# Sub-keys multiplied into the query weights in the mixers, and scores from 512-column products

**Trace summary.** One profiled execution on the slowest core, in us unless ns is written; L12 is line 12 of the kernel. 1 busy time (PEld: TensorE's weight loads), 2 busy tenths in 40 slices (PEclk: granted clock), 3 DMA queues, 4 the chain that ended last, 5 costly groups with the idle time before them and its releaser, 6 DMA issues.

```text
span 3404.4 us, 46351 instructions
## 1 busy us (share of the span) xinstructions
PE 3273.6 (96%) x17054; PEld 2753.7 (81%) x17054; DVE 2590.0 (76%) x5319; ACT 1238.5 (36%) x2289; POOL 1564.4 (46%) x969
## 2 busy tenths in 40 slices
PE   8999899999998779999999999999999999999997
PEld 3566358777876769999898999998999999999996
DVE  0232126888887879999999898889899998888866
ACT  1232233333432653333333333333433333333333
POOL 1100000578876428888788888433233332222201
PEclk9999999999999989999999999999999999999998
DMA  9600535666666579999999999998898999999943
GB/s 395 250 21 8 211 149 192 180 178 194 165 183 184 176 278 352 343 347 358 336 348 344 356 361 357 381 356 345 353 374 342 368 371 350 358 350 350 349 160 121
DMA packets 290762, 952.91 MB, mean 280 GB/s; under 512 B 92905, under 2 KB 146281, under 8 KB 231793
## 3 DMA queue, kind: packets, MB, share of 16 engines
q1 hardware_dynamic: 154322, 513.36, 40.6%
q0 software_dynamic: 135936, 436.53, 37.2%
q10 hardware_dynamic: 288, 0.16, 0.0%
HBM read 888.70 MB, written 61.24 MB: 279 GB/s over the span
## 4 chain that ended last, share of the span: by engine, by line
PE 57%; DVE 4%; DMA 2%; issue 0%; ACT 0%; SPq 0%; DVEq 0%; ACTq 0%
PE bank L1624 29%; PE bank L1638 28%; DMA work<-in_u 2%; DVE ring L1751 1%; DVE uL L1937 1%; DVE acc L1768 0%; DVE vL L1932 0%; DVE ga L1964 0%; ACT uR L1711 0%; DVE slots L1873 0%; DMA work<-x_scratch 0%; DVE cL L1929 0%; DVE st L1897 0%; DVE slots L1894 0%; DVE slots L1912 0%
## 5 line engine op out<-in xcount | busy, mean ns | idle before, releaser
L1585 POOL DMA_INDIRECT ring<-in_uv,slots x384 | 583.3, 1519 | 799.4 <-DVE carry L1768 686.6
L161 POOL DMA_INDIRECT g_cells<-slots x384 | 703.0, 1831 | 379.2 <-DVE slots L1350 260.5
L1624 PE MATMUL bank<-hR,uR 128*128 128x384 f32 x2048 | 690.1, 337 | 19.2 <-DVE uL L1937 19.2
L1624 PE MATMUL bank<-hR,uL 128*128 128x384 f32 x2048 | 690.0, 337 | 0.0
L1624 PE MATMUL bank<-hL,uR 128*128 128x384 f32 x2048 | 688.2, 336 | 0.0
L1697 ACT ACTIVATE cR<-ga 128x384 fp32r<-128x384 f32 x256 | 134.6, 526 | 946.2 <-PE bank L1638 691.0
L1638 PE MATMUL bank<-vR,cR 128*128 128x512 f32 x1536 | 477.5, 392 | 0.7 <-DVE slots L1873 0.7
L1638 PE MATMUL bank<-vR,cL 128*128 128x512 f32 x1536 | 476.0, 391 | 0.0
L1638 PE MATMUL bank<-vL,cR 128*128 128x512 f32 x1536 | 475.7, 391 | 0.0
L1751 DVE CUSTOM_DVE_ANT_0 ring<-ring,slots 128x1024 f32<-128x1024 f32 x384 | 467.7, 1255 | 0.0
L1624 PEld LDWEIGHTS bank<-hR,uR 128*128 128x128 f32 x2048 | 386.6, 189 | 31.1 <-DVE uL L1937 21.3
(11 more groups left out here) (290 smaller groups left out, 4107.0 us busy)
## 6 DMA issues: line engine op xcount, KB each, us to landing
work<-in_u SPq DMA_DIRECT2D x256, 512.0 KB, 6.5
work<-in_v SPq DMA_DIRECT2D x256, 512.0 KB, 7.1
work<-in_w_pq SPq DMA_DIRECT2D x36, 2048.0 KB
work<-in_w_o SPq DMA_DIRECT2D x18, 2048.0 KB
g_cells<-work POOLq DMA_DIRECT2D x32, 768.0 KB, 7.3
work<-g_blocks SPq DMA_DIRECT2D x32, 768.0 KB, 13.5
work<-g_cells SPq DMA_DIRECT2D x32, 768.0 KB, 9.1
work<-in_w_mod SPq DMA_DIRECT2D x8, 2048.0 KB
```

The lines of the kernel that those rows point to most:

```text
L161: pool.indirect_dma_start(out=cells_of(g_dram, i), out_offset=bass.IndirectOffsetOnAxis(ap=slots[:, i, D + k:D + k + 1].bitcast(U32), axis=0),
L1585: pool.indirect_dma_start(out=ring[:, k % R, :], out_offset=None, in_=a["uv"], in_offset=bass.IndirectOffsetOnAxis(ap=ids[:, k // P, k % P ...
L1624: mm = pe.matmul(A[t][:, 0:CW], w[:, t, k, :], h[:, k, :], start=(k == 0 and w is uR and h is hR), stop=(k == DK - 1 and w is uL))
```

**Old kernel.**

| what | before |
|---|---|
| median of three runs | 3407.02 us |
| profiled execution, its own time | 3406.51 us |
| its span | 3404.4 us |
| TensorE busy | 3273.6 us (96%) |
| VectorE busy | 2590.0 us (76%) |
| ScalarE busy | 1238.5 us (36%) |
| GpSimd busy | 1564.4 us (46%) |
| DMA, mean over the span | 280 GB/s |

**Reference program.**

```python
def peer(h, w_pq, sub_keys, u_tab, v_tab):
    q = (hf @ w_pq).reshape(T, PEER_HEADS, 2, PEER_HALF)        # (1152, 8, 2, 128)
    s = jnp.einsum('thsd,hskd->thsk', q, sub_keys)              # 16 lists of 128 scores
    s_top, i_top = lax.top_k(s, PEER_TOPK)
    cand_s = (s_top[:, :, 0, :, None] + s_top[:, :, 1, None, :]).reshape(...)
    f_s, f_pos = lax.top_k(cand_s, PEER_TOPK)
    ids = jnp.take_along_axis(cand_i, f_pos, axis=-1)
    g = jax.nn.softmax(f_s, axis=-1)
    # then, per token: sum over its 128 experts of g * gelu(u . h) * v
```

**Patch.** In the mixers, ahead of the first projection, eight pieces of the transposed query weights (1 MB each, two buffers) are multiplied with the sub-keys in 32 blocks, evicted by ScalarE and stored to DRAM. In the middle stage the queries and `qs` go away: a group of four score lists is eight 512-column products of the tile's turned rows with the multiplied weights, and these come from DRAM in place of `w_pq`. VectorE's lists, ScalarE's spreading of their numbers and the decoding come one slot earlier.

```diff
 # mixers, SyncE
+                sp.wait_ge(m_used, 2)
+                for p in range(2):
+                    sp.dma_start(piece[p], a["w_pqT"][p, :, :].rearrange("p (l d) -> p l d", l=4)).then_inc(ml[p], 16)
+                sp.wait_ge(m_used, 3)
+                sp.dma_start(sub[:, :, :], a["sub"]).then_inc(ml[2], 16)
                 for n, (at, w) in enumerate(Z):
                     sp.dma_start(w_in[:, :, at:at + w], a["w_in"][:, :, at:at + w]).then_inc(zl[n], 16)
...
 # mixers, ScalarE, ahead of act_gelu(act, 0)
+                for b in range(4 * NPIECE):
+                    p, k = divmod(b, 4)
+                    act.wait_ge(m_used, NM + b + 1)
+                    if k == 0 and p >= 2:
+                        act.wait_ge(fold_out[p % 2], fold_first[p % 2] + p // 2 * 16)
+                    act.activation(folded[p % 2][:, k * 512:(k + 1) * 512], PS[b % 4][:, :],
+                                   ACT.Copy).then_inc(m_row, 1)
+                    if k == 3:
+                        act.wait_ge(m_row, NM + b + 1)
+                        g, half = divmod(p, 2)
+                        act.dma_start(g_dram[2][g, :, half * 2048:(half + 1) * 2048], folded[p % 2]).then_inc(
+                            fold_out[p % 2], 16)
+                        if p + 2 < NPIECE:
+                            act.dma_start(piece[p % 2], a["w_pqT"][p + 2, :, :].rearrange(
+                                "p (l d) -> p l d", l=4)).then_inc(ml[p % 2], 16)
+                for k in range(2):
+                    act.wait_ge(fold_out[k], fold_first[k] + NPIECE // 2 * 16)
...
 # mixers, TensorE, ahead of project(pe, 0, 0, first=True)
+                pe.wait_ge(ml[2], 32)
+                for p in range(NPIECE):
+                    pe.wait_ge(ml[p % 2], (p // 2 + 2) * 16)
+                    for k in range(4):
+                        b = 4 * p + k
+                        pe.wait_ge(m_row, max(NM, NM + b - 3))
+                        for l in range(4):
+                            mm = pe.matmul(PS[b % 4][:, l * NKEY:(l + 1) * NKEY], piece[p % 2][:, l, k * P:(k + 1) * P],
+                                           sub[:, 4 * (p // 2) + l, :], start=True, stop=True)
+                        mm.then_inc(m_used, 1)
+                pe.wait_ge(m_row, NM + 4 * NPIECE)
...
 # middle stage, TensorE
-                def query(i, g):
...
-                def score(i, g):
-                    ps = bank("score", i, g)
-                    pe.wait_ge(*emptied("query", i, g))
...
-                    for l in range(4):
-                        mm = pe.matmul(ps[:, l * NKEY:(l + 1) * NKEY], qs[:, g % 2, l, :], sub[:, 4 * g + l, :],
-                                       start=True, stop=True)
+                    w, ps = weights("score", i, g), bank("score", i, g)
+                    for k in range(DK):
+                        mm = pe.matmul(ps[:, :], slots[:, i, k * P:(k + 1) * P], w[:, k * 512:(k + 1) * 512],
+                                       start=(k == 0), stop=(k == DK - 1))
                     mm.then_inc(w_mm, 1)
...
                     if h == 1 and 0 <= i - 2 < NT:
-                        query(i - 2, 2)
+                        score(i - 2, 2)
...
                         if 0 <= i - 2 < NT:
-                            query(i - 2, 3)
+                            score(i - 2, 3)
...
                         if 0 <= i - 1 < NT:
-                            query(i - 1, 0)
-                            query(i - 1, 1)
                             score(i - 1, 0)
+                            score(i - 1, 1)
...
 # middle stage, ScalarE
-                    if 0 <= n - 2 * H - 1 < LAST * H:
-                        spread(*divmod(n - 2 * H - 1, H))
-                    if h == 0 and i >= 3:
-                        exps(i - 3)
+                    if 0 <= n - 2 * H < LAST * H:
+                        spread(*divmod(n - 2 * H, H))
+                    if h == 3 and 0 <= i - 2 < LAST:
+                        exps(i - 2)
...
 # middle stage, VectorE
-                    if h == 0 and i >= 3:
-                        decode(i - 3)
+                    if h == 3 and 0 <= i - 2 < LAST:
+                        decode(i - 2)
                     if h == 0 and i - 1 == LAST:
                         residual_in(LAST)
-                    if 0 <= i - 2 < LAST:
-                        lists(i - 2, h)
+                    if 0 <= n + 1 - 2 * H < LAST * H:
+                        lists(*divmod(n + 1 - 2 * H, H))
```

More of the change, by code:

```diff
@@ L127, in build @@
         g_dram = [nc.dram_tensor("g_blocks", [CB, P, NKEY, TB], F32, kind="Internal").ap(),
-                  nc.dram_tensor("g_cells", [GRID, 1], F32, kind="Internal").ap()]
+                  nc.dram_tensor("g_cells", [GRID, 1], F32, kind="Internal").ap(),
+                  nc.dram_tensor("keys_scratch", [4, P, DK * 512], F32, kind="Internal").ap()]
         gate_dram = nc.dram_tensor("gate_scratch", [2, P, D], F32, kind="Internal").ap()
@@ L211, in mixer_inputs @@
         hs = [hT[:, :, :], hT1]
+        NPIECE = 8
+        piece = [flat[:, 8192:10240], big[:, 6144:8192]]
+        piece = [x.rearrange("p (l d) -> p l d", l=4) for x in piece]
+        folded = [flat[:, b * 2048:(b + 1) * 2048] for b in range(2)]
+        sub = big[:, 8192:10240].rearrange("p (l k) -> p l k", l=HS)
+        fold_out, fold_first = [None, sem("a_fold")], (16, 0)
         zero = free[:, D:D + ZW]
@@ L218, in mixer_inputs @@
         ml = [sem(f"a_m{k}") for k in range(NM)]
+        fold_out[0] = ml[3]
         kl, zl = sem("a_kv"), [sem(f"a_in{n}") for n in range(len(Z))]
@@ L578, in number @@
         W[key] = len(W)
-        if key[0] in ("mod", "mix", "query"):
+        if key[0] in ("mod", "mix", "score"):
             WEIGHTS.append(key)
@@ L595, in middle @@
                     number("use2", 2 * n)
[L596 to L601, removed]
+        if h == 0 and 0 <= i - 1 < NT:
+            number("mix", i - 1, 0)
+            number("mix", i - 1, 1)
         if h == 1 and 0 <= i - 2 < NT:
-            number("query", i - 2, 2)
+            number("score", i - 2, 2)
         if h == 2:
-            if 0 <= i - 2 < NT:
-                number("score", i - 2, 2)
             if 0 <= i - 1 < NT:
@@ L610, in middle @@
             if 0 <= i - 2 < NT:
-                number("query", i - 2, 3)
+                number("score", i - 2, 3)
         if h == 3:
-            if 0 <= i - 2 < NT:
-                number("score", i - 2, 3)
             if i - 2 in STILES:
@@ L618, in middle @@
             if 0 <= i - 1 < NT:
-                number("query", i - 1, 0)
-                number("query", i - 1, 1)
                 number("score", i - 1, 0)
+                number("score", i - 1, 1)
     def groups(n):
@@ L633, in middle @@
         wr = work[:, :].rearrange("p (b c) -> p b c", b=2)
-        sub = sb(c, "sub", [P, HS, NKEY])
         pr = sb(c, "pr", [P, NKS])
@@ L655, in middle @@
         rs = sb(c, "rs1", [P, 1])
-        qs = sb(c, "qs", [P, 2, 4, P])
         s = carry[:, :].rearrange("p (l k) -> p l k", l=HS)
@@ L727, in load @@
                         sp.wait_ge(w_mm, W[WEIGHTS[at - 2]] + 1)
-                    name = {"mod": "w_mod2", "mix": "w_o", "query": "w_pq"}[key[0]]
-                    sp.dma_start(wr[:, at % 2, :], a[name][key[-1], :, :]).then_inc(wr_in[at % 2], 16)
+                    src = {"mod": a["w_mod2"], "mix": a["w_o"], "score": g_dram[2]}[key[0]]
+                    sp.dma_start(wr[:, at % 2, :], src[key[-1], :, :]).then_inc(wr_in[at % 2], 16)
                 def load_x(i):
@@ L747, in _ @@
                             sp.dma_start(dst[:, :], a[src]).then_inc(const_in, 16)
-                        sp.dma_start(sub[:, :, :], a["sub"]).then_inc(const_in, 16)
                         load_x(0)
@@ L754, in _ @@
                     if h == 1 and 0 <= i - 2 < NT:
-                        load("query", i - 2, 2)
+                        load("score", i - 2, 2)
                     if h == 2 and 0 <= i - 2 < NT:
-                        load("query", i - 2, 3)
+                        load("score", i - 2, 3)
                     if h == 3 and 0 <= i - 1 < NT:
-                        load("query", i - 1, 0)
-                        load("query", i - 1, 1)
+                        load("score", i - 1, 0)
+                        load("score", i - 1, 1)
                         sp.wait_ge(x1_ready, i)
@@ L770, in _ @@
                             sp.dma_start(gate_dram[m, :, :], gl[:, m, :]).then_inc(gate_out, 16)
-                sp.wait_ge(w_mm, W["query", LAST, 3] + 1)
+                sp.wait_ge(w_mm, W["score", LAST, 3] + 1)
                 for k in range(2):
@@ L862, in back, with score @@
                     mm.then_inc(w_mm, 1)
-                def query(i, g):
+                def score(i, g):
                     if g == 0:
@@ L867, in query @@
                         pe.wait_ge(*emptied("turn", i, 1))
-                    w, ps = weights("query", i, g), bank("query", i, g)
```

(55 more changed lines are left out.)

**Effect.** Run time went up by 1.5%.

The changed kernel takes 3456.07 us, the median of four runs (3454.29 to 3458.43), beside 3404.53 us of the kernel before: a ratio of 1.015 (95% interval 1.0132 to 1.0168), 51.5 us slower. The profiled execution has a span of 3454.4 us.

What follows compares the result with a forecast made beforehand. TensorE was taken to bound the middle stage, and one queue's DMA traffic the multiplication in the mixers. 3407 + 75 for the multiplication - 54 of return = 3428 us, 8 times in 10 between 3388 and 3465.

Steps and rivals of the forecast that it cites:

- 75 us for the multiplication: Mixers, ahead of the first projection: 14.7 MB through one queue at about 205 GB/s, 72 us, 75 with the last round trip.
- a return of 54 us in the middle stage: Middle stage and its tail: 42 us from direct scores plus roughly 12 us from lists and decoding one slot ahead.
- 42 us for the direct scores: Middle stage, TensorE: 5.5 us a tile, 50 us for nine tiles, of which 42 us are left after VectorE's waits and load.
- 12 us for lists and decoding one slot ahead: Behind the last tile of the middle stage: lists and decoding one slot ahead shorten the tail by roughly 12 us.
- 8 us for VectorE's load: Middle stage: lists wait for same-slot scores and VectorE's load rises towards 90%, so 42 of 50 us are left.
- The weights of the first projection: Mixers: the later weights of w_in were to hide behind the multiplication; no separate time was given.
- The experts: Expert stage, after the middle stage: its time was left alone, with no change forecast.
- The forecast's strongest way to a faster kernel: Mixers and middle: scalar queue's larger DMA share makes multiplication about 45 us, return 65, kernel 3387; faster by over 0.2%: 0.28.

**Why the forecast had the direction and missed the size.**

The forecast was 3428 us, 21 us slower than before: 75 us for the multiplication less a return of 54 us in the middle stage. It came out 51.5 us slower. The main cause of the loss is the multiplication in the mixers: with it left out, and all else of the change kept, the kernel took 3381.74 us in place of 3456.07 us, so it costs 74.3 us. It stands between the modulation and the first projection, with nothing of TensorE to do beside it. In the trace it is 28.6 us of products at full clock, 36.4 us of waits for six fetches, and 14.6 us that are nearly all products at the lower clock behind such a wait. The miss lies in the return.

**The multiplication, forecast at 75 us, was right in size, partly by luck.** The reasoning was that 14.7 MB through one queue get half of the full DMA engines, 205 GB/s. The queue got 170 GB/s of 421 GB/s, at which 14.7 MB would be 86 us, and the products at the lower clock were not in the sum. The last store, which was, ran beside the first projection; that projection came 80.6 us later, and the following tiles of the mixers then ran 6.9 us shorter (308.0 us from the first projection to the first head, 314.9 us before). The Trainium skill, "DMA: Bandwidth & Descriptors", section "Issuing engines are not separate DMA queues", says that transfers started by different engines run on the same 16 DMA engines and interleave. This trace agrees: the fill's queue held 45.5% of the engines and the multiplication's 40.4%. The fill was only a part, however: with it put behind the multiplication, the multiplication still took 55.9 us, and the kernel 3445.18 us.

**The return, forecast at 54 us, was the step that failed.** With the multiplication left out the kernel was 22.5 us faster than before, not 54 (18.2 us of it, in the trace, between the first head and the first expert product). Two terms made up the 54: 42 us for the direct scores, and 12 us for lists and decoding one slot ahead. Of the 31.5 us that are missing, 23.4 us belong to the second, whose sign was wrong, and the rest, some 8 us, to the first.

The direct scores were put at 5.5 us a tile, 50 us for nine tiles, less 8 us for VectorE's load. A tile became 4.74 us shorter (76.2 to 71.47 us between output projections), where 5.5 us had been taken from rows whose durations overlap. From start to start, the four query groups were 4 x 7.22 = 28.9 us (799.39 - 792.17, the next row's start less the group's), and the eight 512-column chains that replace them are 2 x 13.73 = 27.5 us (four of them from 861.87 to 875.60). The wider products as such bring 1.4 us; most of the gain is the four rounds of score products, 4 x 0.89 = 3.6 us, that are no longer there. VectorE did not take the 8 us: between the second and the eighth output projection it was busy 84% of the time (79% before), and TensorE waited 7.6 us there, 6.5 us before. But nine tiles do not gain 4.74 us each. Six intervals do, from the second output projection to the eighth, 28.4 us in all (25.4 us with the lists put back). The interval before them holds the scores of one tile only and gains 2.4 us. From the eighth to the first one-hot product TensorE waits, mostly for VectorE and ScalarE, 25.5 us even with the lists put back (19.8 us before), and only 4.3 us are gained there. With the lists put back, the direct scores alone shortened the stretch from the first head to the first expert product by 32.0 us (875.5 to 843.5 us). By subtraction of whole times they are worth 22.5 + 11.4 = 34 us against the kernel before; no run had them without the multiplication and with the old lists.

Lists and decoding one slot ahead were put at 12 us of gain, and they cost as much: put back in their old slot, with all else kept, the kernel took 3444.66 us, 11.4 us less. The forecast counted a slot less of VectorE's work behind the last tile, as if its inputs were there a slot earlier. They are not: three of four lists now wait for scores of their own slot (two of four before), and in the last two tiles the decoding, the exponentials and ScalarE's eviction of the turned-back rows queue up behind them in order, until TensorE waits 17.7 us for that eviction (3.6 us with the lists put back). The forecast had named this same coupling as a load on VectorE, but only as lost gain in the middle, and there the lists one slot ahead gained 3.1 us.

**The rest.** The weights of the first projection did arrive behind the multiplication, as forecast: TensorE waited 0.69 us ahead of it, for the last eviction and not for the weights. The experts took 2165.5 us before and 2160.1 us after, which is within what single runs differ by (3401.24 to 3409.55 us for the kernel before); no cause is claimed. The forecast's strongest way to a faster kernel, a multiplication of 45 us because the scalar queue gets the larger share of the DMA engines, and a return of 65 us, came in neither half: they were 74.3 and 22.5 us.

**What to carry to other kernels.**

Work that is done once instead of once per tile still has to stand beside other work to be cheap; here it was put ahead of the first dependent instruction, delayed that by 80.6 us and cost 74.3 us, against some 34 us of gain that was spread over the tiles. Before moving a consumer one slot ahead, see whether its input is made in that slot: if it is, the wait passes through the in-order queues to whatever stands behind it. And count a group of pipelined products from start to start, since their durations overlap.

**What the runs showed of the hardware.**

A wider float32 product brought little: a record of 128 columns follows the last after 7.22 / 64 = 0.113 us, 0.88 ns a column, and one of 512 columns after 3.43 / 8 = 0.429 us, 0.84 ns a column.

Beside the fill a fetch of 1 MB took 12.8 to 19.5 us from issue to landing and a store 8.2 to 15.0 us; with the fill moved away, 7.4 to 14.6 us and 3.9 to 12.0 us.

The waits for the fetches cost TensorE twice: after a wait of 10.87 us the granted clock of the next piece was 0.60, and it took 6.2 us rather than 3.7. The Trainium skill, "TensorE: Matmul & The Clock Gate", section "What's actually happening", names two states, 1.2 GHz when idle or cold and 2.4 GHz when busy. The trace agrees: pieces at a granted clock of 1.00 took 3.7 to 3.8 us, and the piece at 0.60, spent mostly at the lower level, 6.2 us.
